# A hybrid decoder step on eight cores: convolution norm summed in another order, and some weight low parts made on VectorE

## What was changed

Low parts: tile 4 and tiles 13 to 19 are now subtracted by VectorE (`late_w`), tile 4 between the two halves of chunk 2's scaling, the others at the end of the step that comes two tiles ahead; the rest stay with GpSimd. The convolution's norm: the sum over channels takes blocks in order 0 to 7 and waits for the last taps only ahead of block 6; the two parts of block 5 are added by TensorE, through an identity matmul into the same bank, and ScalarE copies the sum out; the squares and their sum go by pairs of blocks and not by halves; the table load of ScalarE comes ahead of the squares.

```diff
--- before.py
+++ after.py
@@ -156,7 +156,7 @@
...
 PE_TAPS = (2, 3, 4, 5)
 SPLIT_TAP = 15
-LN_ORDER = (0, 1, 6, 7, 2, 3, 4, 5)
+LN_ORDER = (0, 1, 2, 3, 4, 5, 6, 7)
 DIAG_PIECE = 2
@@ -438,6 +438,7 @@
...
 IN_AT = {x: t for t, x in enumerate(IN_FIRST)}
 AHEAD = 2
+DVE_REST = [IN_SLOTS] + list(range(13, SPLIT_TILES))
 XO_KS = (slice(0, 3), slice(3, 6), slice(6, 8))
@@ -624,7 +625,7 @@
...
         xh_done, xl_done = sem("xh_done"), sem("xl_done")
         v_summed, diag_done, gate_scaled = sem("v_summed"), sem("diag_done"), sem("gate_scaled")
-        const_in, vec_in, wl_first = sem("const_in"), sem("vec_in"), sem("wl_first")
+        const_in, vec_in, wl_first, wl_late = sem("const_in"), sem("vec_in"), sem("wl_first"), sem("wl_late")
         page_in, page_index_done = [sem(f"page_in{n}") for n in range(4)], sem("page_index_done")
@@ -650,8 +651,8 @@
...
         n_squared, n_summed, n_rstd, n_out = sem("n_squared"), sem("n_summed"), sem("n_rstd"), sem("n_out")
         gate_done = sem("gate_done")
-        hist_in, hist_done, glu_done, acc_done, centred, acc_squared, ln_rstd, ln_scaled, ln_out = (
-            sem(n) for n in ("hist_in", "hist_done", "glu_done", "acc_done", "centred", "acc_squared", "ln_rstd", "ln_scaled", "ln_out"))
+        hist_in, hist_done, glu_done, acc_done, split_done, centred, acc_squared, ln_rstd, ln_scaled, ln_out = (
+            sem(n) for n in ("hist_in", "hist_done", "glu_done", "acc_done", "split_done", "centred", "acc_squared", "ln_rstd", "ln_scaled", "ln_out"))
         tokens_stored, state_stored, glu_stored, y_stored = (sem(n) for n in ("tokens_stored", "state_stored", "glu_stored", "y_stored"))
@@ -772,11 +773,18 @@
...
             awaited = {}
 
+            def rest_ready(t):
+
+                if 1 <= t < IN_SLOTS:
+                    return wl_first, t
+                by_dve = sum(u <= t for u in DVE_REST)
+                return (wl_late, by_dve) if t in DVE_REST else (wl_done, max(t - IN_SLOTS, -1) + 2 - by_dve)
+
             def ready(done, n):
...
                 if awaited.get(done, 0) < n:
                     awaited[done] = n
-                    pe.wait_ge(*{"wh": (wh_done, n), "wl": (wl_first, n - 1) if 2 <= n <= IN_SLOTS else (wl_done, max(n - IN_SLOTS, 0) + 1), "xh": (xh_done, n), "xl": (xl_done, n)}[done])
+                    pe.wait_ge(*{"wh": (wh_done, n), "wl": rest_ready(n - 1), "xh": (xh_done, n), "xl": (xl_done, n)}[done])
 
@@ -1080,16 +1088,21 @@
...
                         if i == 2 and q == CW // 2:
                             pe.wait_ge(diag_done, 4)
-                        mm = pe.matmul(b[:, 0:OWN], diag[i % 2][q], glu[:, PE_TAPS[i], 1 + q:1 + q + OWN], start=(q == first_tap), stop=(q == CW - 1))
+                        mm = pe.matmul(b[:, 0:OWN], diag[i % 2][q], glu[:, PE_TAPS[i], 1 + q:1 + q + OWN], start=(q == first_tap), stop=(q == CW - 1 and i < 3))
+                    if i == 3:
+                        pe.wait_ge(split_done, 1)
+                        mm = pe.matmul(b[:, 0:OWN], ident, conv_acc[:, PE_TAPS[i], 0:OWN], start=False, stop=True)
                 elif kind == "lm":
-                    pe.wait_ge(acc_done, 1 + len(DVE_TAPS))
+                    pe.wait_ge(acc_done, 2)
                     for n, k in enumerate(LN_ORDER):
+                        if n == KD - 2:
+                            pe.wait_ge(acc_done, 1 + len(DVE_TAPS))
                         if k in PE_TAPS:
...
                 elif kind == "lv":
                     for k in range(KD):
-                        pe.wait_ge(acc_squared, 1 + 2 * k // KD)
+                        pe.wait_ge(acc_squared, 1 + k // 2)
                         mm = pe.matmul(b[:, 0:OWN + 1], ones[:, :], xsq[:, k, HALO:E], start=(k == 0), stop=(k == KD - 1))
@@ -1449,15 +1462,19 @@
...
                             last.then_inc(diag_done, 1)
                     last.then_inc(diag_done, 1)
-                elif kind == "pc" and args[0] < 3:
+                elif kind == "pc":
                     k = PE_TAPS[args[0]]
                     wait_full(act, *st)
+                    if args[0] == 3:
+                        act.activation(conv_acc[:, k, 0:OWN], b_of(*st)[:, 0:OWN], ACT.Copy).then_inc(ev(*st), 1)
+                        act.preload_act_table_set(LN_EXP)
+                        continue
                     act.activation(conv_acc[:, k, 0:OWN], b_of(*st)[:, 0:OWN], ACT.Identity, bias=vcol(V_BDW, k)).then_inc(ev(*st), 1)
                 elif kind == "lv":
-                    for half, ks in enumerate((slice(0, KD // 2), slice(KD // 2, KD))):
-                        act.wait_ge(centred, half + 1)
+                    for pair in range(KD // 2):
+                        ks = slice(2 * pair, 2 * pair + 2)
+                        act.wait_ge(centred, pair + 1)
                         act.activation(xsq[:, ks, HALO:E], conv_acc[:, ks, :], ACT.Square).then_inc(acc_squared, 1)
-                    act.preload_act_table_set(LN_EXP)
                     wait_full(act, *st)
@@ -1483,6 +1500,12 @@
...
                     dve.wait_ge(xh_done, 2 * ch + half + 1)
                     dve.tensor_tensor(xl[ch][:, ks, :], xn[ch][:, ks, :], xh[ch][:, ks, :].bitcast(F32), ALU.subtract).then_inc(xl_done, 1)
+
+            def late_w(t):
+
+                s = t % IN_SLOTS
+                dve.wait_ge(wh_done, t + 1)
+                dve.tensor_tensor(wl[:, s, :], w_raw[:, s, :], wh[:, s, :].bitcast(F32), ALU.subtract).then_inc(wl_late, 1)
 
@@ -1512,6 +1535,8 @@
...
                     dve.wait_ge(x_rstd, ch + 1)
                     for k in range(KD):
+                        if ch == 2 and k == KD // 2:
+                            late_w(IN_SLOTS)
                         dve.scalar_tensor_tensor(xn[ch][:, k, :], xn[ch][:, k, :], vcol(V_MIX0, k), rstd_x[ch],
@@ -1959,13 +1984,11 @@
...
                             else:
                                 step.lagged(dve.scalar_tensor_tensor(d, s, vcol(V_WDW + q, k), d, ALU.mult, ALU.add))
+                            if g == 1 and q == SPLIT_TAP and k == DVE_TAPS[1][0]:
+                                dve.sem_inc(split_done, 1)
                     step.settle()
                     if q1 == CW:
                         dve.sem_inc(acc_done, 1)
-                elif kind == "pc" and args[0] == 3:
-                    d = conv_acc[:, PE_TAPS[3], 0:OWN]
-                    wait_full(dve, *st)
-                    dve.tensor_tensor(d, d, b_of(*st)[:, 0:OWN], ALU.add).then_inc(ev(*st), 1)
                 elif kind == "dw":
@@ -1979,7 +2002,7 @@
...
                     for k in range(KD):
                         last = dve.scalar_tensor_tensor(conv_acc[:, k, :], b_of(*st)[:, 0:OWN + 1], -1.0 / D, conv_acc[:, k, :], ALU.mult, ALU.add)
-                        if k == KD // 2 - 1:
+                        if k % 2 and k < KD - 1:
                             last.then_inc(centred, 1)
@@ -2000,6 +2023,8 @@
...
                     if args[0] < 3:
                         add_square(args[0], KD - 1).then_inc(n_summed, 1)
+                if st in IN_AT and IN_AT[st] + AHEAD in DVE_REST[1:]:
+                    late_w(IN_AT[st] + AHEAD)
 
@@ -2095,7 +2120,7 @@
...
                     pool.wait_ge(glu_done, KD)
                     store(o["glu"], glu[:, :, E - CW:E], glu_stored)
-                if st in IN_AT and IN_SLOTS <= IN_AT[st] + AHEAD < SPLIT_TILES:
+                if st in IN_AT and IN_SLOTS <= IN_AT[st] + AHEAD < SPLIT_TILES and IN_AT[st] + AHEAD not in DVE_REST:
                     rest_w(IN_AT[st] + AHEAD)
             for done, n in ((tokens_stored, TOKEN_STORES), (state_stored, STATE_STORES), (glu_stored, 16)):
                 pool.wait_ge(done, n)
```

## The program it belongs to

```python
def layer_norm(x, g, b, eps=LN_EPS):
    xf = x.astype(jnp.float32)
    mu = jnp.mean(xf, axis=-1, keepdims=True)
    xc = xf - mu
    var = jnp.mean(xc * xc, axis=-1, keepdims=True)
    y = xc * lax.rsqrt(var + eps) * g.astype(jnp.float32) + b.astype(jnp.float32)
    return y.astype(x.dtype)

def conformer_conv(xn, buf, w_pw1, b_pw1, w_dw, b_dw, ln_g, ln_b, w_pw2, b_pw2):
    a, gate = jnp.split(xn @ w_pw1 + b_pw1, 2, axis=-1)
    h = a * jax.nn.sigmoid(gate)
    x_ext = jnp.concatenate([buf.astype(h.dtype), h], axis=1)
    buf_new = x_ext[:, -(CONV_W - 1):]
    h = causal_dwconv(x_ext, w_dw) + b_dw        # 31 taps for each channel
    h = jax.nn.silu(layer_norm(h, ln_g, ln_b))
    return h @ w_pw2 + b_pw2, buf_new
```

## The kernel as it stood

| | |
|---|---|
| time, median of 3 runs | 753.38 us (two of them 750.18 and 753.38) |
| the profiled execution | 749.2 us, span of its slowest core (core 3) 747.4 us |
| spans of the eight cores | 739.0 to 747.4 us, mean granted clock 0.979 to 0.983 |
| busy share of the span | TensorE 95%, its weight loads 92%, VectorE 47%, ScalarE 34%, GpSimd 12% |
| the chain that ended last | TensorE 88%, VectorE 5%, transfers 2%, ScalarE 2% |
| GpSimd's subtraction for the low parts (L2018) | 17 times, 53.1 us, mean 3127 ns |
| TensorE's idle time put down to it | 3.6 us, one wait |
| VectorE's multiply-adds of the convolution (L1961) | 134 times, 35.6 us, 3% of the chain |

### One profiled run, no edit

One profiled execution on the slowest core, in us unless ns is written; L12 is line 12 of the kernel. 1 busy time (PEld: TensorE's weight loads), 2 busy tenths in 40 slices (PEclk: granted clock), 3 DMA queues, 4 the chain that ended last, 5 costly groups with the idle time before them and its releaser, 6 DMA issues.

```text
span 747.4 us, 13176 instructions; the slowest of 8 cores (739.0 to 747.4 us)
## 1 busy us (share of the span) xinstructions
PE 710.6 (95%) x5525; PEld 684.4 (92%) x5525; DVE 348.0 (47%) x880; ACT 255.0 (34%) x552; POOL 88.1 (12%) x79
## 2 busy tenths in 40 slices
PE   3989999999999999998999999999999979999997
PEld 2679999999989997787899999999999979999996
DVE  1763350576784797597742221211177943222111
ACT  4731222127684746777422000000110742000100
POOL 1063341133130000000000440000000000000000
PEclk9989999999999997899999999999999999999999
DMA  8922504150100243030779984559986108876500
GB/s 256 295 79 78 197 29 171 65 163 29 58 0 1 88 143 132 0 114 12 278 257 313 331 296 181 182 205 333 334 316 196 62 1 279 292 225 191 198 1 30
DMA packets 14684, 119.86 MB, mean 160 GB/s; under 512 B 1772, under 2 KB 3056, under 8 KB 7840
## 3 DMA queue, kind: packets, MB, share of 16 engines
q1 hardware_dynamic: 12944, 107.47, 43.1%
q0 software_dynamic: 1680, 11.54, 4.3%
HBM read 117.24 MB, written 2.67 MB: 160 GB/s over the span
## 4 chain that ended last, share of the span: by engine, by line
PE 88%; DVE 5%; DMA 2%; ACT 2%; issue 1%; POOL 1%; DVEq 0%
PE bank L770 27%; PE bank L792 26%; PE bank L1069 12%; PE bank L805 4%; DVE xn_room L1961 3%; PE bank L862 2%; PE bank L1101 2%; DMA ring<-in_w_in 1%; PE bank L1024 1%; PE bank L820 1%; PE bank L1046 1%; PE bank L835 1%; PE bank L971 1%; DMA xn_room<-in_x 1%; PE bank L903 1%
## 5 line engine op out<-in xcount | busy, mean ns | idle before, releaser
L770 PE MATMUL bank<-xn_room,big 128*128 128x160 f32 (+1 forms) x800 | 103.0, 288 | 0.0
L770 PEld LDWEIGHTS bank<-xn_room,big 128*128 128x128 f32 x800 | 101.1, 191 | 0.0
L1924 DVE TENSOR_TENSOR xn_room<-bank,xn_room 128x160 f32<-128x160 f32 (+1 forms) x44 | 13.6, 309 | 124.4 <-PE bank L770 113.3
L2018 POOL TENSOR_TENSOR wl<-ring,wh 128x1040 fp32r<-128x1040 f32 x17 | 53.1, 3127 | 125.5 <-ACT wh L1131 125.5
L1437 ACT ACTIVATE xn_room<-xn_room 128x160 f32<-128x160 f32 (+1 forms) x44 | 14.3, 325 | 145.5 <-DVE xn_room L1924 145.5
L792 PE MATMUL bank<-xh,wh 128*128 128x384 f32 (+2 forms) x320 | 60.6, 333 | 0.0
L792 PE MATMUL bank<-xh,wl 128*128 128x384 f32 (+2 forms) x320 | 56.4, 319 | 3.6 <-POOL wl L2018 3.6
L770 PE MATMUL bank<-xn_room,ring 128*128 128x160 f32 (+1 forms) x432 | 56.5, 288 | 0.0
L792 PE MATMUL bank<-xl,wh 128*128 128x384 f32 (+2 forms) x320 | 56.0, 318 | 0.0
L792 PEld LDWEIGHTS bank<-xh,wh 128*128 128x128 f32 x320 | 52.1, 195 | 3.7 <-issue 3.1
L770 PEld LDWEIGHTS bank<-xn_room,ring 128*128 128x128 f32 x432 | 54.9, 191 | 0.0
(11 more groups left out here) (414 smaller groups left out, 1211.0 us busy)
## 6 DMA issues: line engine op xcount, KB each, us to landing
big<-in_w_gu SPq DMA_DIRECT2D x13, 2048.0 KB, 10.7
ring<-in_w_in SPq DMA_DIRECT2D x28, 520.0 KB, 4.1
big<-in_w_dn SPq DMA_DIRECT2D x8, 1408.0 KB, 7.2
ring<-in_w_gu SPq DMA_DIRECT2D x5, 2048.0 KB, 9.5
gdn_room<-in_w_gu SPq DMA_DIRECT2D x4, 2048.0 KB, 9.0
ring<-in_w_dn SPq DMA_DIRECT2D x4, 1408.0 KB, 6.7
gdn_room<-in_w_dn SPq DMA_DIRECT2D x4, 1408.0 KB, 7.7
ring<-in_w_pw SPq DMA_DIRECT2D x2, 2048.0 KB, 10.1
```

What stands on the lines that cost most here:

```text
L770: mm = pe.matmul(out[0][:, u * E:u * E + E - c0], w[:, 2 * (j % 2) + u, k, :], xf[:, k, c0:E], start=(k == 0), stop=(k == KD - 1))
L1924: dve.tensor_tensor(g, b[:, 0:E - c0], r, ALU.mult).then_inc(gate_scaled, 1)
L2018: pool.tensor_tensor(wl[:, s, :], w_raw[:, s, :], wh[:, s, :].bitcast(F32), ALU.subtract).then_inc(wl_done, 1)
```

## Timing with the edit

New time over old: 0.9906, so faster.

The changed kernel took 745.6 and 744.8 us where the kernel before took 750.18, 753.38 and 752.29 us: a ratio of 0.9906, 95% interval 0.9878 to 0.9935. (In every session some executions had cores that ran at a lower clock for a long stretch; the ratios leave these executions out.)

A forecast was written before the change was run, and what follows sets the result against it. TensorE, busy 95% of the span, was taken to bound the kernel. Savings of 6.1, 1.2 and 1.0 us made 8.3 us off about 752 us: 744 us expected, range 738 to 751.

The forecast's parts named there:

- Tile 4: Input stage: VectorE makes this low part ahead of need, ending TensorE's 3.60 us wait and 2.5 us of slower matmuls: 6.1 us.
- Tiles 13 to 19: Input stage: TensorE never waits for these low parts, so moving them to VectorE was counted as zero.
- its way to a slower time: Input stage: VectorE, waiting in order for rounded tiles, stalls TensorE four times, some 6 us each: about 768 us; slower, chance 0.03.
- The norm: Convolution's norm, serial from 598.82 to 604.60 us: 1.2 us won in the sum over channels, 1.0 us in the variance.
- The sum over channels: Convolution's norm: six blocks summed while the last taps run, about 0.5 of 2.02 us left behind them; 1.2 us won.
- The variance: Convolution's norm, first centring to end of variance: 3.72 us falls to 2.7 us by working in pairs; 1.0 us won.
- its tail: End of the variance: only two blocks of the sum of squares stand behind the last pair's square, 0.5 us.
- Weights move along: Later stages: their weights are loaded when slots come free, so the loads move along with the shorter stages.

## Looking back

### Why the prediction was right in its total and wrong in its parts

**The main cause.** The kernel is faster mainly because TensorE no longer stands still for the low part of weight tile 4 on the cores that set the time. With that low part alone moved to VectorE the kernel took 0.9969 of before (interval 0.9940 to 0.9997). The changed kernel with that one move taken back took 0.9991 (0.9969 to 1.0013), no gain that can be measured. The shorter norm alone gave 0.9987 (0.9958 to 1.0015). These intervals overlap; the stage does not: TensorE waited 3.6 us for that low part on 10 of the 24 cores of the three profiles in which GpSimd made it at its own time, and on none of the 48 cores of the six in which VectorE made it. The norm's 1.87 us on every core come next, and tiles 13 to 19 on VectorE took about 1 us of them back.

**Tile 4: right mechanism, right size on a core, wrong as a term of the sum.** The prediction read, on the slowest core, 3.6 us of waiting and about 2.5 us of slower matmuls behind it (the granted clock there was 0.50 from 45 to 49 us, TensorE's 1.2 GHz), and took 6.1 us off the kernel. On the two cores that had the stall, tile 4 went from 17.5 and 17.7 us to 11.3 us, 6.2 and 6.4 us. But the other six had taken 11.3 us all along, and the slowest of them ended at 742.8 us, 4.6 us ahead of the slowest core. The page of the profile shows the slowest core, and its stall was read as the kernel's. Tile 4 alone was worth 2.3 us (0.0031 of 750.5 us). This is the step that failed.

What makes a core stall is the meeting of two engines. Timelines of core 2 of the kernel before, which did not stall, and of core 3, which did:

```profile
36.53 6.47 DVE L1515 SCALAR_TENSOR_TENSOR xn_room<-xn_room,first,big 128x384 f32<-128x384 f32 x8
37.28 2.66 POOL L2018 TENSOR_TENSOR wl<-ring,wh 128x1040 fp32r<-128x1040 f32 x1 [14.39 <-ACT wh L1131]
```

```profile
36.65 4.32 DVE L1515 SCALAR_TENSOR_TENSOR xn_room<-xn_room,first,big 128x384 f32<-128x384 f32 x8
...
39.05 9.71 POOL L2018 TENSOR_TENSOR wl<-ring,wh 128x1040 fp32r<-128x1040 f32 x2 [16.04 <-ACT wh L1131]
40.88 5.61 DVE L1485 TENSOR_TENSOR xl<-xn_room,xh 128x1536 fp32r<-128x1536 f32 x2
```

On core 2 GpSimd came 0.75 us after VectorE's first scaling and was done in 2.66 us, while the eight scalings took 6.47 us. On core 3 it came 2.40 us after, the scalings kept their 4.32 us, and GpSimd's first subtraction (tile 4) took 5.83 us, to 44.9 us, which TensorE paid for. The Trainium skill, "SBUF — State Buffer", section "SBUF: two separate sides", says that VectorE and GpSimd share a pair of ports which one instruction holds to its end while the other engine blocks. The trace agrees: one scaling on core 2 took 2.77 us where the others took 0.6 us.

**Tiles 13 to 19: counted as nothing, cost about 1 us.** The prediction held that TensorE never waits for these low parts and that VectorE has the time. Both hold, and VectorE's busy time did not grow. But VectorE works in order: it waits for ScalarE to round tile 14 (14.45 us on core 3) ahead of work that TensorE needs sooner. On cores with the same clock history the changed kernel lost 0 to 1.15 us, as the cores differ, ahead of the first sum of squares of the keys, and some 0.15 us more ahead of the last. With these seven tiles given back to GpSimd the mean of that stage fell from 200.8 to 199.7 us. The prediction named this order as its way to a slower time, with four stalls of some 6 us; it came at a small fraction of that price.

**The norm: 2.2 us expected, 1.87 us measured, on every core.** The sum over channels gave 1.26 us (from the end of TensorE's last tap to its end, 3.27 us before and 2.01 us after; 1.2 expected). The variance gave 0.61 us where 1.0 was expected (from the end of that sum to the end of the sum of squares, 3.76 us before and 3.15 us after). The mis-sized term is its tail: the estimate let only two blocks stand behind the last square, but the sixteen matmuls of the sum take 2.02 us in a row as before, from 1.09 us after the first centring. TensorE, not the squares, now sets their end.

**Weights move along: held.** The prediction let the weights of later stages come as much earlier as the stages before them got shorter. No wait for a weight transfer shows among TensorE's waits of the changed kernel.

**The total.** 8.3 us were expected from 752 us. The first timing of the whole change shows 7 us, the later one with more executions 2.8 us (0.0038 of 750 us), so by the larger sample the sum was nearly three times too large; the stated range of 738 to 751 us was wide enough for both. That the first timing came near the sum is luck in part: of tile 4's 6.1 us only 2.3 us came off the kernel, and the term counted as nothing cost about 1 us.

### What to carry to other kernels

A profile of the slowest core shows what that core paid; before a wait is counted as time of the kernel, look for it on the other cores and take the distance to the slowest core without it as the bound. Work moved to an engine that has time still lands in that engine's order: look at what it will wait for there, and what stands behind it. When a serial tail is cut into pieces, see which engine is back to back once the pieces overlap, and size the tail by that one.

### What the runs showed of the hardware that was not expected

**GpSimd may be shut out through several VectorE instructions.** In the three profiles where GpSimd made tile 4's low part at its own time (the kernel before, the norm changed alone, the changed kernel with that low part back on GpSimd), it started at most 0.98 us after VectorE's first scaling of chunk 2 on 14 cores and took 2.4 to 2.9 us. On 10 cores it started 1.4 to 2.8 us after it and took 5.5 to 6.8 us, always ending some 8.2 us after that first scaling. On core 3 of before it started while the fifth scaling ran; three more scalings and one longer subtraction, which VectorE began later, passed ahead of it. This is longer than one instruction of the other engine, so here the measurement goes beyond a lock held for one instruction. Why VectorE goes first there, and why GpSimd, made to start 2.36 us after the first scaling on all eight cores, got in on two of them after one instruction, stays open.

**A little less idling can save a stretch at half clock.** Before, TensorE fell to 1.2 GHz for a stretch behind the norm on every core. With the shorter norm it kept 2.4 GHz there on 16 of the 40 cores of five profiles (the whole change twice, the norm alone, and the changed kernel with tile 4 or with tiles 13 to 19 back on GpSimd). The third number from the end is the granted clock: core 3 of the kernel before (607 to 611 us), then cores 3 and 4 after (604 to 608 us).

```profile
607.00:611.00 4.00, 3.88 (x22) 3.91 (x23) 0.86 (x4) 2.04 (x8) 0.00 (x0) 0.62 0.02 6
```

```profile
604.00:608.00 4.00, 4.00 (x39) 4.00 (x38) 1.67 (x7) 0.93 (x3) 0.00 (x0) 1.00 0.00 0
```

```profile
604.00:608.00 4.00, 4.00 (x25) 4.00 (x25) 0.93 (x3) 0.31 (x1) 0.00 (x0) 0.63 0.00 0
```

The output products behind the norm took 14.95 us on core 3 and 16.49 us on core 4, against 15.9 to 16.3 us before. The Trainium skill, "TensorE: Matmul & The Clock Gate", section "Part 1: The HAM clock gate (the "warmup" mystery)", says that the slow clock is the default and that activity releases it. The trace agrees: TensorE had stood still between the stages of the norm ahead of each drop (1.25, 1.74 and 2.52 us on core 3 before; 1.13 and 2.52 us on core 4 after). On core 3 after it stood still for the same 1.13 and 2.52 us, and no drop came.

**Cores of one execution differ by up to 5 us in the scan.** The scan is the stage between the input products and the output projection. In seven profiles it took 88.0 to 93.7 us, also where only the norm behind it was changed (88.2 to 92.5 us). It goes with the clock: the granted clock over the stage was 0.92 on core 2 of the kernel before, which took 88.0 us and was at 1.2 GHz (0.50) from 283 to 296.7 us, and 0.85 on core 4 of the changed kernel timed again, which took 93.7 us and was at 1.2 GHz from 281 to 304.8 us. The kernel before has the least spread, 1.6 us in one profile; whether the change has a part in the rest stays open. So a gain of 2 us on every core shows in the slowest core's time only roughly.
